# A decoder step with an expert FFN: best keys taken from PSUM in the query stage, and an elementwise stage without GpSimd

## The chip, the cores and the metric

One core of a Trainium2 chip runs the whole program. The metric is the device time of one execution in microseconds; the time of the kernel before is the median of three runs. The five engines are TensorE (PE, its weight loads PEld), VectorE (DVE), ScalarE (ACT), GpSimd (POOL) and SyncE (SP). SP issues DMAs on the hardware queue, POOL issues indirect gathers on the software queue; both feed the same 16 DMA engines.

## What is computed

1024 prompt tokens and 8 x 4 sample tokens go through one layer of width 1024. An input projection feeds two branches: sliding-window attention and an RWKV-7 recurrence. Both are lifted, gated, summed and projected to the residual. Then comes the expert FFN, which is the larger part of the time:

```
q = (xt @ w_query).reshape(PEER_BLOCK, PEER_HEADS, 2, D_KEY_HALF)
s = jnp.einsum("thcd,hcnd->thcn", q, sub_keys)          # 8 heads x 2 halves x 128 keys
sv, si = lax.top_k(s, PEER_TOPK)                        # 16 best keys of each half
cand_s = sv[:, :, 0, :, None] + sv[:, :, 1, None, :]    # 256 pairs
best_s, best_pos = lax.top_k(cand_s, PEER_TOPK)         # 16 best pairs: the experts
gate = softmax(best_s)
act = gelu(einsum("thkd,td->thk", expert_u[idx], xt))
y = einsum("thkd->td", gate * act, expert_v[idx])
```

Every token thus reads 8 x 16 rows of `expert_u` and of `expert_v`, 8 KB together. Ahead of the recurrence stands an elementwise part: decay, in-context learning rate `a`, normalised `kk`, and the products that the chunked recurrence needs.

```
kk = k * k_k;  kk = kk * rsqrt(max(sum(kk * kk), 1e-24))
k = k * (1.0 + (a - 1.0) * k_a)
```

## The kernel before, in words

**Two programs in one.** The *front* computes everything up to the scores, in five blocks of 1, 2, 2, 2 and 1 tiles of 128 tokens (the last block also holds the 32 sample tokens). The *experts* part gathers and sums. It goes by units: one unit is one head of one tile, 66 in all (64, and 2 that hold four heads of the sample tokens each). A unit takes 8 slots; in one slot two rows per token (2 x 1 MB) are gathered by POOL into a ring of 10 buffers (`fetch`, L2099), dotted with the token by DVE (L2225), weighted by ACT (L2285, L2291), and accumulated either by PE through a diagonal (ACT L2303, PE L2338) or by DVE (L2124), after which POOL may fetch into that buffer again. 528 slots in all.

**The order of the work.** Each engine runs one instruction stream, written out ahead of time. Every piece of the front yields a position (`START`, `lengths`: in each block norm, proj, att, el, ch, out, merge, op, qy; the last also datt and dec). `pace` and `reached` say which position the front has reached at which slot, with the slot at which each block's query stage starts its gathers fixed by `FETCHED`; `interleave` (L160) merges the two. So which slots stand in which stage is fixed. Block by block the query stage (qy) has slots 0 to 4, 46 to 61.5, 167 to 185.5, 293 to 315.5 and 426.5 to 450, the elementwise stage (el) of blocks 1 to 4 slots 20.5 to 23, 103 to 109, 227.5 to 234 and 354.5 to 360. Between stages that use the same SBUF or the same PSUM banks every engine adds one to a semaphore and waits for all five (`fenced`, L568 to L572), POOL and SP included.

**Query stage.** For each of 16 head halves PE makes the query (8 products, L1162), ACT copies it to SBUF (L1506), PE makes the scores into PSUM banks 2 and 3 of `front` (`score` L1143, product L1149), ACT copies them to `score_out` (`score` L1488, copies L1495 and L1498), and SP stores both halves of a head for each tile to `score_rows` in HBM (L763). SP waits for those stores at the fence (L771). SP also loads the query's weights (L613, four buffers of 512 KB) and at position 40 the next block's x columns (L620).

**Best keys.** SP loads a unit's scores back (`scores_sp`, `score_rows`, L2014 to L2033; it waits for the store to have landed, L2018, and for DVE to have used the buffer, L2024). DVE then takes five steps for each unit (`experts_dve`): `keys_first` (L2133: MAX8, FIND_INDEX8, MATCH_REPLACE8 on both halves), `keys_second` (L2150: MAX8 and FIND_INDEX8 on what is left, and the table of 256 sums), `pairs` (L2165), `ids_first` and `ids_second` (L2181 to L2204). `rankings` (L179) puts the steps one to a slot, no earlier than 9 slots ahead of the unit's first row, no more than AHEAD = 8 units ahead, not in el or ch, and not before position `scored(u) + 26`, where `scored` is the start of that head in its query stage. ACT turns the key numbers to float (`ids_cast`, L2263) and makes the exponentials (`exps`).

**Elementwise stage.** DVE: `kk` times its factor (L1693), one scan of the decays over all four column groups (L1698, its restarts given by a mask that POOL writes into `t_1`, L1934 and L1937), a maximum (L1701), a reciprocal and product (L1704, L1706), `a` times `kk` (L1711), two products with the inverse decay (L1715, L1717), and the bonus (L1720). POOL (`front_pool`, L1898): the mask, the ends of the decays (L1943), r times decay (L1945), the factor of k (L1949) and its product with k (L1953), times r_k (L1958), times r (L1961), decay times kk (L1964) with the starts copied over it (L1968). PE waits for L1961 before its last product (L796), ACT for L1953 before it overwrites k (L1403), DVE for L1953 and L1961. POOL's stream also holds the fetches, so both wait for each other in order.

## Time and profile before

| | us |
|---|---|
| median of 3 runs (3874.15 to 3884.37) | 3877.06 |
| the profiled execution | 3876.08 |
| its span in the profile | 3874.3 |
| PE, DVE, ACT, POOL busy | 2974.2, 2766.3, 1440.4, 1354.7 |
| DMA queues: gathers 1107.36 MB, SP's 270.07 MB | 70.4% and 18.7% of 16 engines' span |
| start of the query stages of blocks 0 to 4 | 231, 784, 1577, 2392, 3312 |
| start of the elementwise stages of blocks 1 to 4 | 493, 1159, 1983, 2824 |

The span is 1.8 us shorter than the execution's time; both come from the same execution. The granted clock of TensorE is 0.873 of full speed on average. A table by stretches gives for each the busy time of each engine and the mean share of time in which the 16 DMA engines were busy; a share near 1 says that the stretch could not have moved its bytes faster. An idle engine says nothing about the bound until it is known what it waits for.

### The profile page before, as it was taken

How to read it: one execution, taken by the hardware profiler on the slowest of the kernel's cores; microseconds unless marked ns; L12 is line 12 of the kernel's file. 1: busy time of each engine (PE TensorE's matmuls, PEld its weight loads, DVE VectorE, ACT ScalarE, POOL GpSimd, SP SyncE). 2: the span in 40 equal slices, each digit the busy share in tenths (PEclk: the TensorE clock that was granted, in tenths of full speed). 3: DMA queues.
4: the chain of work that ended last, by engine and by line, in shares of the span. 5: the costliest groups of instructions: out<-in, count | busy, mean ns of one | idle time of the engine just before them, and what ended most of it. 6: DMA issues, size and time to landing. Idle time of an engine off the chain costs nothing.

```text
span 3874.3 us, 51091 instructions
## 1 busy us (share of the span) xinstructions
PE 2974.2 (77%) x17733; PEld 1917.9 (50%) x17733; DVE 2766.3 (71%) x5576; ACT 1440.4 (37%) x3923; POOL 1354.7 (35%) x1218
## 2 busy tenths in 40 slices
PE   6867668977887897859778897767677877766666
PEld 5846456665534564537336574544244644432221
DVE  2324878567988788668878796778677785786676
ACT  3212433234464354324353452233443353333232
POOL 0011242132345432323354433334355432434442
PEclk8878779988889998979789998888888789989888
DMA  4377757899998999989889999999889799999998
GB/s 159 120 270 294 279 203 274 312 382 366 408 379 337 385 416 417 410 354 420 355 336 407 417 422 399 418 370 384 335 307 414 309 378 401 411 420 421 412 421 331
DMA packets 262995, 1380.68 MB, mean 356 GB/s; under 512 B 33913, under 2 KB 70521, under 8 KB 126402
## 3 DMA queue, kind: packets, MB, share of 16 engines
q0 software_dynamic: 152064, 1107.36, 70.4%
q1 hardware_dynamic: 110674, 270.07, 18.7%
q8 instruction: 140, 2.29, 0.2%
q14 instruction: 117, 0.96, 0.1%
HBM read 1345.64 MB, written 32.70 MB: 356 GB/s over the span
## 4 chain that ended last, share of the span: by engine, by line
PE 32%; DMA 29%; DVE 11%; issue 7%; ACT 3%; POOL 3%; SPq 2%; DVEq 0%; POOLq 0%; ACTq 0%
DMA ring<-in_uv_dram,expert_id 21%; PE acc L2338 11%; PE front L1107 5%; DMA weights_in<-in_w_all_dram 5%; PE front L815 4%; PE front L964 3%; DVE ring L2225 3%; PE front L1162 2%; DVE y_dve L2124 2%; PE front L1125 2%; POOL ring L2099 2%; DMA score_rows<-score_out 1%; PE front L796 1%; DMA s_unit<-score_rows 1%; DMA h_tile<-in_final_g_dram 1%
## 5 line engine op out<-in xcount | busy, mean ns | idle before, releaser
L2099 POOL DMA_INDIRECT ring<-in_uv_dram,expert_id x1056 | 1232.4, 1167 | 2358.5 <-PE acc L2338 1226.5
L2225 DVE CUSTOM_DVE_ANT_0 ring<-ring,h_tile 128x1024 f32<-128x1024 f32 x1056 | 1279.6, 1228 | 359.1 <-DMA ring<-in_uv_dram,expert_id 323.8
L2338 PE MATMUL acc<-ring,diag 128*128 128x512 f32 (+1 forms) x2472 | 1302.3, 668 | 296.3 <-ACT diag L2303 213.7
L2338 PEld LDWEIGHTS acc<-ring,diag 128*128 128x128 f32 (+1 forms) x2472 | 486.1, 208 | 897.5 <-issue 492.7
L2124 DVE SCALAR_TENSOR_TENSOR y_dve<-ring,weights,y_dve 128x1024 f32<-128x1024 f32 x429 | 550.5, 1283 | 43.3 <-ACT weights L2291 27.1
L2285 ACT ACTIVATE acts<-dots 128x2 f32<-128x2 f32 x528 | 107.2, 203 | 991.4 <-DVE dots L2225 981.5
L815 PE MATMUL front<-hT,weights_in 128*128 128x257 f32 (+6 forms) x1600 | 311.2, 352 | 36.0 <-DVE hT L1574 25.6
L1162 PE MATMUL front<-h2T,weights_in 128*128 128x256 f32 (+2 forms) x1280 | 266.5, 367 | 62.5 <-DMA weights_in<-in_w_all_dram 61.1
L815 PEld LDWEIGHTS front<-hT,weights_in 128*128 128x128 f32 (+2 forms) x1600 | 268.0, 192 | 91.8 <-DVE hT L1574 28.7
L1162 PEld LDWEIGHTS front<-h2T,weights_in 128*128 128x128 f32 x1280 | 232.3, 210 | 115.2 <-issue 92.3
L2303 ACT ACTIVATE diag<-ident,weights 128x128 f32<-128x128 f32 x593 | 221.4, 391 | 117.2 <-PE acc L2338 87.2
L2291 ACT ACTIVATE weights<-acts,gate 128x1 f32<-128x1 f32 x1056 | 254.1, 288 | 17.2
L1107 PE MATMUL front<-hT_again,weights_in 128*128 128x256 f32 (+2 forms) x1280 | 242.9, 347 | 9.6 <-DMA weights_in<-in_w_all_dram 7.6
L1107 PEld LDWEIGHTS front<-hT_again,weights_in 128*128 128x128 f32 x1280 | 214.1, 193 | 42.3 <-issue 16.3
L2285 ACT ACT_TABLE_LOAD x141 | 180.9, 1283 | 6.9 <-DVE dots L2225 4.4
L1125 PE MATMUL front<-weights_in,big 128*128 128x512 f32 (+1 forms) x288 | 145.7, 662 | 43.2 <-DMA weights_in<-in_w_all_dram 23.2
L1125 PEld LDWEIGHTS front<-weights_in,big 128*128 128x128 f32 (+1 forms) x288 | 56.4, 202 | 131.5 <-issue 81.1
L1289 ACT ACTIVATE praw<-front,bias 128x257 f32<-128x257 f32 (+5 forms) x70 | 30.5, 436 | 178.8 <-PE front L815 178.7
L1814 DVE TENSOR_TENSOR gated<-sig,front 128x256 f32<-128x256 f32 (+2 forms) x80 | 29.1, 372 | 83.3 <-PE front L1107 82.0
L2225 DVE DVE_READ_ACCUMULATOR2_ANT dots<- 128x1 f32 x1056 | 87.1, 82 | 0.0
L857 PE MATMUL front<-kT,qT 64*128 64x128 f32 x128 | 38.1, 394 | 63.6 <-DVE sc L1627 36.8
L2138 DVE MAX8 top_s<-s_unit 128x8 f32<-128x128 f32 x132 | 31.8, 282 | 72.6 <-DMA s_unit<-score_rows 72.3
(333 smaller groups left out, 3544.6 us busy)
## 6 DMA issues: line engine op xcount, KB each, us to landing
weights_in<-in_w_all_dram SPq DMA_DIRECT2D x340, 512.0 KB, 8.8
ring<-in_uv_dram,expert_id POOLq DMA_INDIRECT x1056, 11.9
s_unit<-score_rows SPq DMA_DIRECT2D x66, 128.0 KB, 10.2
score_rows<-score_out SPq DMA_DIRECT2D x64, 128.0 KB, 10.1
sub_keys<-in_sub_keys_dram SPq DMA_DIRECT2D x5, 1024.0 KB, 18.1
h_tile<-in_final_g_dram SPq DMA_DIRECT2D x9, 512.0 KB
x_rows<-in_x_dram SPq DMA_DIRECT2D x8, 512.0 KB, 11.2
x_rows<-x_rows SPq DMA_DIRECT2D x8, 512.0 KB, 7.7
```

The source lines that it names most:

```text
L815: z = mm(fb[0:rows, m % 4, lo:1 + N], w[:, k, 0:rows], self.hT[:, k, lo:1 + N], start=(k == 0), stop=(k == KT - 1))
L964: z = mm(out[h, half[k]], lhsT[h, half[k]], rhs[h, half[k]], start=start, stop=stop)
L1107: z = mm(fb[:, s % FB, 0:N], w[:, at + k, :], of[:, k, 0:N], start=(k == 0), stop=(k == count - 1))
L1125: z = mm(fb[0:n, 2 * tl + d, :], merged[:, k, tl * P:tl * P + n], w[:, d * 512:(d + 1) * 512], start=(k == 0), stop=(k == KT - 1))
L1162: z = mm(fb[:, hc % 2, 0:N], w[:, k, :], self.h2T[:, k, 0:N], start=(k == 0), stop=(k == KT - 1))
L2099: e.indirect_dma_start(out=self.ring[:, kk % RING, :], out_offset=None, in_=self.i["uv"], in_offset=bass.IndirectOffsetOnAxis(ap=self.idx[ ...
L2124: e.scalar_tensor_tensor(out=self.ya[:], in0=v, scalar=w, in1=self.ya[:], op0=ALU.mult, op1=ALU.add).then_inc(self.dve_acc, 1)
L2225: n = e.tensor_tensor_reduce(part, part, self.hrow[:, m % 2, :], 1.0, 0.0, ALU.mult, ALU.add, self.dot[:, z, k:k + 1])
L2285: ch(e.activation(self.act[:, z, ks], self.dot[:, z, ks], ACT.Gelu))
L2291: e.mul(self.wt[:, z, k:k + 1], self.act[:, z, k:k + 1], self.gate[:, z, k:k + 1]).then_inc(self.wt_by, 1)
L2303: e.mul(self.diag[:, (n - 1) % 4, 0:w], places[:], self.wt[:, z, k:k + 1]).then_inc(self.diag_by, 1)
L2338: z = e.matmul(self.acc[0:n, d, :], self.diag[:, (at - 1) % 4, 0:n], self.ring[:, kk % RING, D + d * 512:D + (d + 1) * 512], start=first, ...
```

## The change

Three parts. (1) The best keys are found in the query stage: DVE's five instructions per half read the scores from PSUM, for all units of a head together, after position 12 of the head; the stage no longer stores scores, nothing loads them, and `top_s` and `top_i` hold 16 units. PE's scores use banks 2 to 5 and wait for the keys of two heads back; in the last block one head back, with the sample tokens' scores of four heads gathered in banks 4 and 5. The ranking keeps three steps (`pairs`, with the table of sums at its head, `ids_first`, `ids_second`), no earlier than 8 slots ahead and from `keyed_at(u) + 3` on. (2) In the elementwise stage DVE takes POOL's operations, ACT the copies of the ends; the scan runs once per column group over a mask made at the start; the products r_k times ka times r are one fused instruction. (3) POOL keeps in the front its memsets at the start, the last block's shift columns and the decode stage, and is no longer at the fences (four engines wait for four).

The diff, cut to its core:

```diff
-STEPS = 5
+STEPS = 3
+TOPS = 2 * PH
 def scored(u):
-    q = block_of(u // PH)
-    return START[q]["qy"] + 10 * (u % PH if u < TILES * PH else HU * (u - TILES * PH + 1) - 1)
+    return block_of(u // PH), u % PH if u < TILES * PH else HU * (u - TILES * PH + 1) - 1
+def keyed_at(u):
+    q, h = scored(u)
+    return START[q]["qy"] + 10 * h + 13
-            due = SLOTS * u - 9 + n
+            due = SLOTS * u - 8 + n
             while slot < due and (stage_at(slot) in ("el", "ch") or u >= slot // SLOTS + AHEAD - 1
-                                  or reached(slot) < scored(u) + 26):
+                                  or reached(slot) < keyed_at(u) + 3):
...
-        e.wait_ge(self.fence, 5 * fence_no(q, phase))
+        e.wait_ge(self.fence, 4 * fence_no(q, phase))
...
     # front_sp
-                yield S["qy"] + 10 * h + 11
-                e.wait_ge(self.s_by, NHALF * q + 2 * h + 2)
-                for tl in range(tiles):
-                    src = self.sst[:, h % 2, tl, :, :].rearrange("p a k -> p (a k)")
...
-            for h in range(2):
-                e.wait_ge(self.s_out[h], 16 * self.stored(q, PH - 2 + h))
+    def score_bank(self, q, hc):
+        return 2 + hc % 2 if last(q) else 2 + hc % 4
     # front_pe
             def score(hc):
+                h, held = hc // 2, 1 if last(q) else 2
                 e.wait_ge(self.y_by, NHALF * q + hc + 1)
-                if hc >= 2:
-                    e.wait_ge(self.s_by, NHALF * q + hc - 1)
+                if h >= held:
+                    e.wait_ge(self.s_by, PH * q + h - held + 1)
...
     # front_act
+            e.wait_ge(self.el_act, 8 * q + 5)
+            for x, y in zip((self.cqs[:, :, 0:prompt(q) // CH], self.dcum[:]), self.ends(self.t_dec, q)):
+                ch(e.copy(x, y))
...
-            e.wait_ge(self.el_pool, 3 * q + 2)
+            e.wait_ge(self.el_key, 2 * q + 1)
             e.copy(k3, banks4).then_inc(self.el_act, 1)
...
     # front_dve, elementwise stage
-            e.tensor_tensor_scan(cu, t1, dec, 0.0, ALU.mult, ALU.add).then_inc(self.el_dve, 1)
+            for l in range(NP4):
+                n = e.tensor_tensor_scan(four(self.t_cu, N)[:, l, :], starts, four(self.t_dec, N)[:, l, :], 0.0, ALU.mult,
+                                         ALU.add)
...
+            yield S["el"] + 11
+            e.wait_ge(self.el_act, 8 * q + 5)
+            ch(e.tensor_tensor(rh1, dec, r1, ALU.mult))
             yield S["el"] + 15
...
             e.tensor_tensor(kk, kk, t0, ALU.mult).then_inc(self.el_dve, 1)
+            yield S["el"] + 18
+            e.wait_ge(self.el_act, 8 * q + 7)
+            for l in range(NP4):
+                ch(e.tensor_scalar(t13[:, l, :], a3[:, l, :], self.par[:, l, 3:4], self.omka[:, l:l + 1], ALU.mult,
+                                   ALU.add))
+            ch.settle()
+            ch(e.tensor_tensor(ka1, t1, k1, ALU.mult))
+            yield S["el"] + 22
+            ch.settle()
+            e.sem_inc(self.el_key, 1)
+            for l in range(NP4):
+                ch(e.scalar_tensor_tensor(out=t13[:, l, :], in0=ka3[:, l, :], scalar=self.par[:, l, 4:5], in1=r3[:, l, :],
+                                          op0=ALU.mult, op1=ALU.mult))
+            ch.settle()
+            e.sem_inc(self.el_key, 1)
+            yield S["el"] + 26
             e.wait_ge(self.el_dve, 5 * q + 4)
             ch(e.tensor_tensor(a, a, kk, ALU.mult))
-            yield S["el"] + 33
-            ch.settle()
-            e.wait_ge(self.el_pool, 3 * q + 3)
             ch(e.tensor_tensor(ka1, ka1, be1, ALU.mult))
+            ch(e.tensor_tensor(self.big[:, 1:W4], self.t_dec[:, 0:W4 - 1], self.t_kk[:, 1:W4], ALU.mult))
+            yield S["el"] + 30
             ch.settle()
             ch(e.tensor_tensor(be1, be1, a, ALU.mult))
+            for x, y in zip(self.starts(self.big, q), self.starts(self.t_kk, q)):
+                ch(e.tensor_copy(x, y))
...
     # front_dve, query stage
+            for h in range(PH):
+                units = [((FIRST_TILE[q] + tl) * PH + h, self.score_bank(q, 2 * h), tl * P) for tl in range(BLOCK_TILES[q])]
+                if last(q) and h % HU == HU - 1:
+                    units.append((TILES * PH + h // HU, 4, 0))
+                each = [(n % 2, u % TOPS, z, fb[:, bank + z, at:at + NKEY]) for n, (u, bank, at) in enumerate(units)
+                        for z in range(2)]
+                yield S["qy"] + 10 * h + 12
+                e.wait_ge(self.s_done, NHALF * q + 2 * h + 2)
+                for u, _, _ in units:
+                    if u >= TOPS:
+                        e.wait_ge(self.keys_used, u - TOPS + 1)
+                        e.wait_ge(self.sif_by, u - TOPS + 1)
+                for n, y, z, keys in each:
+                    ch(e.max(out=self.sv[:, y, z, 0:8], in_=keys))
+                ch.settle()
+                yield S["qy"] + 10 * h + 12.3
+                for n, y, z, keys in each:
+                    ch(e.max_index(out=self.si[:, y, z, 0:8], in_max=self.sv[:, y, z, 0:8], in_values=keys))
+                    ch(e.match_replace(out=self.kleft[:, n, z, :], in_to_replace=self.sv[:, y, z, 0:8], in_values=keys,
+                                       imm_value=-3.0e38))
+                ch.settle()
+                e.sem_inc(self.s_by, 1)
+                yield S["qy"] + 10 * h + 12.6
+                for n, y, z, keys in each:
+                    ch(e.max(out=self.sv[:, y, z, 8:16], in_=self.kleft[:, n, z, :]))
+                ch.settle()
+                yield S["qy"] + 10 * h + 12.9
+                for n, y, z, keys in each:
+                    ch(e.max_index(out=self.si[:, y, z, 8:16], in_max=self.sv[:, y, z, 8:16],
+                                   in_values=self.kleft[:, n, z, :]))
+                ch.settle()
+                e.sem_inc(self.keyed, 1)
...
     # experts_dve: keys_first and keys_second are gone
-        steps = (keys_first, keys_second, pairs, ids_first, ids_second)
+        steps = (pairs, ids_first, ids_second)
```

## Rows read from the trace of the kernel before

**Rows 1.** The page: busy times, and two DMA queues.
```profile
PE 2974.2 (77%) x17733; PEld 1917.9 (50%) x17733; DVE 2766.3 (71%) x5576; ACT 1440.4 (37%) x3923; POOL 1354.7 (35%) x1218
q0 software_dynamic: 152064, 1107.36, 70.4%
q1 hardware_dynamic: 110674, 270.07, 18.7%
```

**Rows 2.** Query stages: stretch, PE, PEld, DVE, ACT, POOL busy, PEclk, DMA share, GB/s.
```profile
231.00:324.00 93.00, 51.96 (x304) 45.99 (x304) 23.70 (x75) 14.54 (x54) 14.52 (x14) 0.74 0.73 286
784.00:901.00 117.00, 87.12 (x369) 67.36 (x369) 79.23 (x168) 35.09 (x113) 35.32 (x30) 0.88 0.99 393
1577.00:1720.00 143.00, 99.06 (x394) 71.82 (x393) 89.27 (x184) 36.17 (x125) 45.88 (x39) 0.87 0.96 392
2392.00:2552.00 160.00, 114.32 (x410) 78.56 (x409) 110.38 (x228) 42.94 (x149) 56.00 (x49) 0.85 1.01 416
3312.00:3450.00 138.00, 104.36 (x417) 66.17 (x416) 109.59 (x232) 41.36 (x161) 54.87 (x50) 0.89 1.02 421
```

**Rows 3.** The same, elementwise stages of blocks 1 to 4.
```profile
493.00:536.00 43.00, 20.15 (x44) 12.76 (x44) 32.66 (x35) 18.21 (x30) 26.65 (x22) 0.60 0.31 108
1159.00:1214.00 55.00, 37.55 (x100) 19.42 (x102) 41.02 (x49) 26.80 (x54) 35.15 (x28) 0.80 0.74 280
1983.00:2033.00 50.00, 37.01 (x87) 19.23 (x85) 37.57 (x44) 25.16 (x51) 32.93 (x29) 0.83 0.75 292
2824.00:2881.00 57.00, 34.40 (x92) 18.69 (x90) 31.17 (x49) 22.92 (x51) 30.75 (x33) 0.76 0.72 261
```

**Rows 4.** The waits: total us, times, longest us.
```profile
PE front L796 <- POOL el_t L1961: 54.8, 5, 14.7
PE front L1162 <- DMA weights_in<-in_w_all_dram: 61.1, 8, 21.5
DVE big L1715 <- POOL el_t L1961: 29.6, 5, 8.4
```

**Rows 5.** The waits of SP's DMA queue, same columns.
```profile
SPq L771 <- DMA score_rows<-score_out: 62.6, 5, 19.8
```

**Rows 6.** The timeline of DVE, unit 0: start us, us, instruction, idle before.
```profile
247.11 0.49 DVE L2138 MAX8 top_s<-s_unit 128x8 f32<-128x128 f32 x2 [19.00 <-DMA s_unit<-score_rows]
249.50 0.49 DVE L2154 MAX8 top_s<-s_left 128x8 f32<-128x128 f32 x2 [0.62 <-DVE s_left L2145]
250.47 0.29 DVE L2158 FIND_INDEX8 top_i<-top_s,s_left 128x8 uint32<-128x128 f32 x1
250.91 0.42 DVE L2161 TENSOR_TENSOR cand<-top_s 128x256 f32<-128x256 f32 x1
256.63 0.17 DVE L2201 SCALAR_TENSOR_TENSOR expert_id<-pick 128x16 uint32<-128x16 f32 x1
```

**Rows 7.** Busy time by stretches, the stretch with the busiest DVE.
```profile
2231.00:2328.00 97.00, 86.78 (x340) 64.92 (x338) 90.58 (x205) 49.34 (x104) 36.57 (x32) 0.94 1.02 422
```

**Rows 8.** The timeline of DVE, block 2's elementwise stage.
```profile
1162.44 1.14 DVE L1693 TENSOR_SCALAR el_kk<-mix_rk,pair_par 128x256 f32<-128x256 f32 x4
1202.21 2.94 DVE L1715 TENSOR_TENSOR big<-big 128x1024 f32<-128x1024 f32 x1 [7.47 <-POOL el_t L1961]
1205.19 1.23 DVE L1717 TENSOR_TENSOR big<-big,el_a 128x1024 f32<-128x1024 f32 x1
1208.62 1.22 DVE L1720 TENSOR_TENSOR mix_rk<-front,mix_v 128x1024 f32<-128x1024 f32 x1
```

**Rows 9.** The timeline of PE, the second score product of head 0.
```profile
238.48 0.39 PE L1149 MATMUL front<-sub_keys,queryT 128*128 128x128 f32 x2
```

**Rows 10.** Busy time by stretches, attention of block 3, decode.
```profile
1855.00:1983.00 128.00, 98.57 (x251) 47.50 (x251) 104.69 (x261) 61.12 (x194) 50.48 (x42) 0.79 0.90 358
2960.00:3156.00 196.00, 143.20 (x542) 88.97 (x543) 146.60 (x313) 66.84 (x205) 90.74 (x72) 0.80 0.89 349
```

**Rows 11.** The same, the first 10 us after block 3's query stage.
```profile
2552.00:2562.00 10.00, 7.78 (x24) 4.40 (x24) 9.36 (x20) 6.04 (x14) 3.59 (x3) 0.80 0.46 142
```

More of the change, by code:

```diff
@@ L197 @@
 RANKED = rankings()
-def scores_due(u):
-    slot = max(RANKED[u - 2][0] + 1.5, RANKED[u][0] - 2.0)
-    while reached(slot) < scored(u) + 12 and slot < RANKED[u][0] - 0.25:
-        slot += 0.25
-    return slot
 def late(s):
@@ L749, in stages_sp @@
                 e.dma_start(self.h2_d[row:row + n, :], self.h[0:n, tl % 2, :]).then_inc(self.rows_out[tl], 16)
[L750 to L766 removed]
+            if not last(q):
+                yield S["qy"] + 40
+                e.wait_ge(self.q_h, ends_tile(q))
+                e.wait_ge(self.q_turned, 2 * ends_tile(q))
+                for tl in range(tiles):
+                    e.wait_ge(self.rows_out[tl], 32 * stored_rows(tl, q))
+                x_columns(q + 1)
             yield S["qy"] + 81.5
@@ L1559, in front_dve @@
         ch.settle()
+        for lo, hi, every in ((0, NX, CH), (NX, NX + TS, NS)):
+            ch(e.memset(self.within[:, lo:hi].rearrange("p (c w) -> p c w", w=every)[:, :, 0], 0.0))
         ch(e.tensor_tensor(self.bmu[:], self.bias[:, 0:NSHIFT], self.omu[:], ALU.mult))
@@ L1909, in front_pool @@
             if last(q):
+                yield S["proj"]
                 e.wait_ge(self.sh_in, 16)
@@ L1921, in front_pool @@
                     e.tensor_copy(self.lastc[0:rows, m, 1:1 + NB], own[:, :, NS - 1]).then_inc(self.prev_by, 1)
-            yield from self.fenced(e, q, "np", S["proj"] + 64)
-            yield from self.fenced(e, q, "at", S["att"] + 32 * BLOCK_TILES[q] + 4)
-            if last(q):
-                yield from self.fenced(e, q, "da", S["datt"] + 28)
-            r3, k3, v3 = four(self.mrk, N, 0), four(self.mrk, N, 1), four(self.mv, N)
-            t1 = four(self.t_1, N)
-            W4 = NP4 * N
@@ L1944, in front_pool @@
-            yield S["el"] + 14
-            ch(e.tensor_tensor(rh1, self.t_dec[:, 0:W4], self.mrk[:, 0:W4], ALU.mult))
-            yield S["el"] + 18
-            e.wait_ge(self.el_act, 8 * q + 7)
-            for l in range(NP4):
-                ch(e.tensor_scalar(t1[:, l, :], four(self.t_a, N)[:, l, :], self.par[:, l, 3:4], self.omka[:, l:l + 1],
-                                   ALU.mult, ALU.add))
-            yield S["el"] + 22
-            ch.settle()
-            e.tensor_tensor(ka1, self.t_1[:, 0:W4], self.mrk[:, NP4 * NX:NP4 * NX + W4], ALU.mult
-                            ).then_inc(self.el_pool, 1)
@@ L1965, in front_pool @@
-            yield S["el"] + 40
-            ch.settle()
-            for x, y in zip(self.starts(self.big, q), self.starts(self.t_kk, q)):
-                ch(e.tensor_copy(x, y))
-            ch.settle()
-            e.wait_ge(self.el_pool, 3 * q + 3)
-            yield from self.fenced(e, q, "el", S["el"] + 43)
-            yield from self.fenced(e, q, "ch", S["ch"] + CT * BLOCK_TILES[q] + 2)
-            if last(q):
+                yield S["dec"]
+                e.wait_ge(self.fence, 4 * fence_no(q, "ch"))
@@ L2003, in experts_sp @@
     def experts_sp(self, e):
-        rows, scores = self.rows_sp(e), self.scores_sp(e)
-        a, b = next(rows, None), next(scores, None)
-        while a is not None or b is not None:
-            if b is None or (a is not None and a <= b):
-                yield a
-                a = next(rows, None)
-            else:
-                yield b
-                b = next(scores, None)
-    def scores_sp(self, e):
-        def score_rows(u):
-            if u < TILES * PH:
-                q, h = block_of(u // PH), u % PH
-                e.wait_ge(self.s_out[h % 2], 16 * self.stored(q, h))
-            else:
-                for z in range(2):
-                    e.wait_ge(self.s_out[z], 16 * self.stored(NBK - 1, HU * (u - TILES * PH) + 2 + z))
-            if u >= 2:
-                e.wait_ge(self.keys_used, u - 1)
-            e.dma_start(self.sc[:, u % 2, :, :].rearrange("p a k -> p (a k)"), self.s_d[u]
-                        ).then_inc(self.sc_in[u % 2], 16)
-        yield 0.0
-        score_rows(0)
-        yield 0.7
-        score_rows(1)
-        for u in range(2, NU):
-            yield scores_due(u)
-            score_rows(u)
+        yield from self.rows_sp(e)
     def rows_sp(self, e):
@@ L2163, in keys_second @@
                                sv[:, 1, :].unsqueeze(1).to_broadcast([P, TOPK, TOPK]), ALU.add))
-        def pairs(u):
             ch.settle()
+            e.sem_inc(self.keys_used, 1)
             if u:
```

154 lines of the change are left out of this document (39 added, 115 removed).

## The prediction

> **What bounds the kernel now.** I read the profile's page first. PE and VectorE (DVE) are busy 77% and 71% of the span, so neither answers by itself; the two DMA queues together hold the 16 engines 89% of it [rows 1]. The table by stretches then says where. In the query stages of blocks 1 to 4 the DMA share is 0.96 to 1.02 while DVE is busy 62% to 79% [rows 2]: these stages end when the transfers do. In the elementwise stages the share is 0.31 to 0.75 [rows 3]; there a chain of short steps sets the end, and the waits show GpSimd (POOL) in it: PE waits 54.8 us for its last product, DVE 29.6 [rows 4]. The waits of SP's queue show 62.6 us, in five pieces, at the end of the five query stages, for the last score stores to land [rows 5]; every other engine stands at the fence behind that. In stages with the DMA full this cost little, since ten fetches were under way.
>
> **The change, part by part.** Two engines bear on each stretch: the DMA, which is relieved, and DVE, which is loaded. I count both and take the larger.
>
> Score traffic. 66 loads and 64 whole stores of 128 KB go, and 8 stores of 32 KB. The hardware queue spends 18.7% of 3874.3 us on 270.07 MB [rows 1], 2.68 us a MB, so 0.35 us for one of 128 KB. With them go SP's waits for stores, for ScalarE's (ACT's) copies and for DVE's release of the score buffer, behind which weight loads stood.
>
> Keys in the query stage. One unit's key steps ran from 247.11 to 250.76; less the gaps between its batches (0.62 the longest, 0.9 in all) that is 2.74 us of DVE [rows 6]. They are not new work, they are moved: before, a unit's five steps stood in five slots, wherever the ranking put them; now all units of a block stand in its query stage. For blocks 1, 2 and 3 that is 16 units, 43.8 us; for block 4, 8 + 2 units, 27.4 us. What stood there before goes: by the table of rankings 3, 3, 4 and 4 units, 8.2, 8.2, 11.0 and 11.0 us.
>
> Less visible is the ranking. With three steps to a unit in place of five, and admitted 10 positions earlier after a head, pairs and ids of more units fall into the same slots until the lead of AHEAD stops them. Worked out over the slots of the four stages (46 to 61.5, 167 to 185.5, 293 to 315.5, 426.5 to 450), the two rules give 2.3, 2.3, 3 and 4 units before, and 4.7, 5, 6 and 7 after. A unit's pairs and ids take 5.7 us, from 250.91 to 256.80 less the gaps [rows 6]: 13.5, 15.3, 17 and 17 us more.
>
> So DVE's work in the four stages becomes
> block 1: 79.2 - 8.2 + 43.8 + 13.5 = 128.3 us (the stage now takes 117),
> block 2: 89.3 - 8.2 + 43.8 + 15.3 = 140.2 (143),
> block 3: 110.4 - 11.0 + 43.8 + 17 = 160.2 (160),
> block 4: 109.6 - 11.0 + 27.4 + 17 = 143.0 (138) [rows 2].
> The DMA's work falls by 19, 19, 20 and 14 transfers' worth to 109, 131, 153 and 133 us. DVE is now above it in all four. No engine is busy all of a stretch; the fullest DVE stretch I found has 90.58 of 97 us, 0.93 [rows 7]. 571.7 / 0.93 = 615, against 558: **+57 us**. The ends: share 1 gives +14, share 0.83 gives +131. I take 0.93, the nearest row.
>
> The new wait in there: DVE waits once a head for both scores, written half a position after PE's order to make them. Behind it stand dots and accumulations; ACT's weights, then PE's accumulation, then POOL's next fetch wait for those. PE in turn waits for the keys of two heads back (one back in block 4), which is early enough.
>
> PSUM as a source. DVE's read of PSUM costs nothing extra in these rows: the 128x1024 product from `front` took 1.22 us, the one from SBUF 1.23 [rows 8]. I take zero; for 128 columns no row shows it. The Trainium skill, "VectorE: DVE Perf Modes", section "The TRN2 errata — SBUF-src ops pay a fixed extra latency per instruction", speaks against this change: it gives 58 cycles of fixed cost from SBUF and 120 from PSUM at 0.96 GHz; as an estimate from that page, 65 ns on each of six instructions of a unit, 58 units, about 23 us more, which would bring the sum to about 3867.
>
> Block 0's query stage. The second score stands at 238.9 us, the first MAX8 at 247.11 [rows 6, 9]: 8.2 us of store and load go before the first fetch. At its end go some 12.5 us (62.6 / 5) of landing [rows 5], less 2.7 for the last head's keys. DVE has room there (23.7 of 93), the DMA less (0.73) [rows 2]: **-16 us** of 18. Ends 8 and 20.
>
> Score loads elsewhere: 50 x 0.35 = 17.5 us of DMA; most lies in full stretches: **-15**. Ends 0 and 17.5.
>
> Elementwise stages. DVE takes over one 128x1024 product for each of rh, ka and al (1.23 each), four scales (1.14), four fused products of a quarter's width (I estimate a third of a whole one, 0.41 each) and small copies: some 6.6 us at 1024 columns [rows 8]. The scan in four pieces adds tenths. It gets back what POOL's overlap cost it: the same product took 2.94 us beside POOL and 1.23 alone [rows 8], 3 to 5 us a stage. What goes is the waiting on POOL; the idle time of DVE that it does not explain stays. Blocks 1 to 4: 43 to 39, 55 to 48, 50 to 46, 57 to 47 (in the last, POOL also comes late to the fence) [rows 3]; block 0, three. **-28 us**. Ends 0 (other links late) and -45. Next late is DVE itself: its reciprocal, then its own queue of dots. ACT's copies of the cumulated ends are covered by its idle half there.
>
> Elsewhere. Attention, decode attention and decode stages hold 4, 4 and 5 units' keys now; in block 3's attention DVE was busy 105 of 128 us, and there and in decode the DMA was idle 10% and 11%, 34 us [rows 10]; block 2's attention is alike, with less idle. With 2.7 us a unit gone, and rankings moved ahead, I take 26. After block 3's query stage the DMA share is 0.46 for 10 us, the ring emptied during the stall [rows 11]: -5. **-31**. Ends 0 and -47. POOL no longer stands at fences, and fetches go as the ring frees.
>
> At nothing: the mask made once at the start (under the first loads), the square's other target, ACT's 80 dropped score copies (ACT had room), the waits for keys and ids 16 units back.
>
> **Sum**: 57 - 16 - 15 - 28 - 31 = -33, from the profiled execution's 3876.1: 3843. The median of the runs is 1.0 above that execution, too little to add.
>
> **The rivals.**
> A, faster: DVE keeps nearly full (share 0.99, +19 in place of +57), as ACT, PE and SP have less in these stages: 3805. If I overcounted DVE by 8%, the DMA bounds them again (526 us, -32): 3754. For it: weights come in step once SP doesn't wait. Against: no stretch above 0.93.
> B, the elementwise gain isn't there: DVE's added 6.6 us stand in the chain where POOL's did, and only 5 us come: 3866. Against: POOL's waits are 84 us in all, its operations twice as long.
> C, reads of PSUM cost: if each of a unit's six instructions on PSUM (0.28 us) took a quarter more, 58 x 6 x 0.07 / 0.93 = 26 us: 3869. Against: [rows 8]. The Trainium skill's "VectorE: DVE Perf Modes" points this way, with the figure given above.
> D, slower: the new wait couples DVE to PE. PE waited 61.1 us, up to 21.5 at once, for weights in query stages [rows 4], because they queue behind the next block's x columns. Before, dots went on; now DVE stands too. 18 us a block in blocks 1 to 4 makes 615 into 687: 3915. It decides from a DVE share of 571.7 / 648 = 0.88 downward. Against: part of these waits came from SP's waiting for stores, and goes.
> That the change doesn't do what it says I give nothing: no score array in DRAM is left, and POOL's front keeps only the last block's small parts.
>
> **How the numbers follow.** Forecast 0.44, A 0.20, B 0.10, C 0.10, D 0.16. A measurement can tell 0.3%, some 12 us. Faster by more: 0.9 of the forecast, A, half of B, a third of C: 0.68. Within: 0.16. Slower: D, 0.16. The range leaves out the lowest part of A and the upper half of D: 3775 to 3890.
>
> **What would show it.** Right: query stages of blocks 1 to 4 longer, together near 615 us, DVE share about 0.93 and DMA share under 0.95 in them; elementwise stages near 39, 48, 46 and 47; first fetch near 250; no wait of SP at a query stage's end. Wrong: query stages no longer than now with the DMA full (A); DVE waiting for scores over 15 us a block (D); key instructions over 0.33 us (C); elementwise stages as long as now (B).

## The result, and the profile after

The changed kernel takes 3867.8 us, median of 7 runs (3865.2 to 3882.1); the kernel before took 3878.8 in the 7 runs beside them. The ratio is 0.9975, 95% interval 0.9963 to 0.9987: 0.25% faster, some 11 us, where 3843 was forecast. It is inside the range, on the right side, and a third of the size.

The profiled execution took 3882.1 us (span 3880.2), the slowest of the seven. A second profile of the same kernel (e0 below) has a span of 3874.0; where stages are added up, that one is used. First the page, busy times and the two queues [rows 1]:

```profile
PE 2990.0 (77%) x17733; PEld 1925.6 (50%) x17733; DVE 2777.9 (72%) x5655; ACT 1424.1 (37%) x3840; POOL 1256.6 (32%) x1135
q0 software_dynamic: 152064, 1107.36, 71.2%
q1 hardware_dynamic: 91570, 252.76, 17.5%
```

The second queue moved 17.3 MB less and POOL is busy 98 us less; over the whole span little else shows, PE and DVE are within 16 us of before. Busy times by stretches, query stages of blocks 0 to 4 [rows 2], with the columns of that group:

```profile
226.00:304.00 78.00, 48.45 (x304) 42.78 (x304) 42.14 (x177) 11.53 (x39) 13.53 (x14) 0.80 0.82 307
773.00:908.00 135.00, 94.48 (x369) 69.63 (x369) 121.56 (x410) 33.16 (x105) 34.22 (x30) 0.87 0.86 330
1569.00:1722.00 153.00, 103.20 (x391) 72.05 (x389) 134.24 (x434) 37.77 (x124) 40.10 (x40) 0.87 0.91 365
2391.00:2567.00 176.00, 118.75 (x408) 78.63 (x406) 155.52 (x473) 44.55 (x145) 50.02 (x48) 0.85 0.92 368
3309.00:3455.00 146.00, 105.84 (x412) 66.25 (x410) 129.60 (x337) 44.02 (x140) 54.83 (x47) 0.86 0.99 393
```

The last column but one tells the story of blocks 1 to 3: the DMA share, 0.96 to 1.01 before, is 0.86 to 0.92, and DVE (third busy time) holds 0.88 to 0.90 of the stretch. The bound seems to have changed hands there; e6, e7 and e8 put that to the test. In block 4 DVE holds 0.89, but the DMA share is still 0.99, where under 0.95 was forecast. This last stretch is cut at 3455: block 4's query stage has no mark at its end, and DVE's last key searches run to 3468. The elementwise stages of blocks 1 to 4 [rows 3]:

```profile
484.00:525.00 41.00, 20.29 (x44) 12.75 (x44) 35.81 (x45) 20.17 (x33) 8.71 (x6) 0.56 0.38 131
1169.00:1212.00 43.00, 37.07 (x90) 18.82 (x88) 38.48 (x52) 26.85 (x54) 16.70 (x15) 0.84 0.86 339
1990.00:2035.00 45.00, 33.98 (x89) 16.95 (x87) 39.08 (x53) 29.01 (x58) 15.77 (x14) 0.92 0.95 371
2832.00:2876.00 44.00, 33.08 (x90) 18.19 (x88) 32.88 (x58) 24.44 (x56) 16.82 (x14) 0.81 0.86 314
```

They are 2, 12, 5 and 13 us shorter, with POOL's busy time halved. The waits [rows 4, 5], total us, times, longest:

```profile
PE acc L2262 <- DVEq L563: 60.7, 6, 19.7
DVE best_s L2090 <- ACT exp_s L2196: 35.0, 8, 7.6
DVE top_s L1851 <- PE front L1134: 30.9, 3, 14.5
PE front L1134 <- DVEq L1859: 29.7, 8, 6.1
```

No wait of SP for score stores is left. In its place PE stands at the fence that ends the query stage until DVE's queue gets there (first line): 19.7, 19.7 and 13.2 us of it lie at the ends of the stages of blocks 1, 2 and 3. The second line is new. The third is the wait that rival D needed: 10.3 and 14.5 us of it lie in block 0's stage, 6.1 in block 1's, none in those of blocks 2 to 4. The fourth is PE's wait for the keys before it writes those banks again: 25.6 us of it, in 6 waits, lie in block 4's stage, which the prediction had as "early enough"; in blocks 1 to 3 there is none.

The stages side by side. A stage runs from the first record of its first instruction to that of the next stage, so the lengths are worked out from the trace's starts. The column of block 4 holds its query stage and all that comes after it, "all else" holds all stages not named, the other attention stages included, and the spans are those of the profiled executions.

| kernel | query 0 | 1 | 2 | 3 | 4 to the end | elementwise, 5 | attention 1 | all else | span | median |
|---|---|---|---|---|---|---|---|---|---|---|
| before | 93.3 | 117.2 | 142.7 | 160.1 | 562.0 | 230.4 | 71.1 | 2497.4 | 3874.3 | 3877 to 3879 |
| changed (e0) | 77.7 | 134.5 | 154.0 | 176.5 | 570.8 | 196.5 | 79.4 | 2484.5 | 3874.0 | 3869.9 |
| e1 | 91.7 | 122.7 | 142.8 | 159.9 | 563.2 | 196.1 | 70.8 | 2501.8 | 3849.0 | 3850.3 |
| e2 | 77.6 | 135.1 | 154.5 | 175.5 | 573.5 | 229.9 | 79.4 | 2468.0 | 3893.6 | 3894.5 |
| e3 | 92.8 | 118.5 | 137.3 | 152.8 | 559.0 | 229.5 | 72.1 | 2486.0 | 3848.0 | 3851.7 |
| e4 | 94.5 | 120.7 | 142.6 | 159.9 | 561.5 | 230.1 | 70.9 | 2491.0 | 3871.2 | 3870.6 |
| e5 | 79.4 | 119.5 | 131.4 | 157.2 | 560.5 | 193.0 | 71.0 | 2495.3 | 3807.3 | 3808.5 |
| e6 | 77.8 | 128.1 | 145.2 | 166.3 | 562.7 | 196.4 | 79.6 | 2478.4 | 3834.4 | 3831.5 |
| e7 | 83.2 | 157.5 | 178.0 | 199.4 | 589.2 | 195.1 | 80.4 | 2481.5 | 3964.3 | 3956.9 |
| e8 | 80.0 | 112.9 | 132.0 | 151.6 | 558.0 | 194.6 | 71.3 | 2502.4 | 3802.9 | 3790.3 |
| e9 | 78.1 | 135.1 | 154.4 | 176.5 | 572.7 | 195.1 | 75.2 | 2466.8 | 3853.9 | 3859.2 |
| e10 | 80.1 | 119.7 | 131.2 | 156.5 | 559.4 | 230.6 | 71.9 | 2491.5 | 3841.0 | 3840.8 |
| e11 | 94.4 | 120.5 | 141.8 | 159.8 | 562.0 | 230.5 | 70.8 | 2491.5 | 3871.4 | 3879.3 |

The line of e11 gives the scatter of "all else": that kernel is as fast as before (ratio 1.0006), and the column still differs by 6. So by e0 the query stages of blocks 1 to 4 cost 54 us more, block 0's 16 less, the elementwise ones 34 less, and everything else together 5 less, not 46. The two spans lie 0.3 us apart and the medians 8, so up to 8 us of gain isn't in this sum; even if all of it belonged to "everything else", that would be 13. Why so little came there is the question that the experiments had to answer.

### The profile page after: what moved, and what is told of

Its sections match the earlier page's. It is cut to its first block and busy times, and to the rows that moved or that the text cites. A ratio compares the mean times of both kernels' runs of the same rounds, so it can differ in the third digit from the quotient of the medians.

```text
span 3880.2 us, 50602 instructions
## 1 busy us (share of the span) xinstructions
PE 2990.0 (77%) x17733; PEld 1925.6 (50%) x17733; DVE 2777.9 (72%) x5655; ACT 1424.1 (37%) x3840; POOL 1256.6 (32%) x1135
## 5 line engine op out<-in xcount | busy, mean ns | idle before, releaser
L2044 POOL DMA_INDIRECT ring<-in_uv_dram,expert_id x1056 | 1219.4, 1155 | 2576.7 <-PE acc L2262 1206.7
L1146 PE MATMUL front<-h2T,weights_in 128*128 128x256 f32 (+2 forms) x1280 | 260.4, 361 | 15.1 <-DMA weights_in<-in_w_all_dram 13.7
L1088 PE MATMUL front<-hT_again,weights_in 128*128 128x256 f32 (+2 forms) x1280 | 241.6, 346 | 10.3 <-DMA weights_in<-in_w_all_dram 8.3
L1106 PEld LDWEIGHTS front<-weights_in,big 128*128 128x128 f32 (+1 forms) x288 | 56.3, 203 | 136.0 <-issue 79.7
L838 PE MATMUL front<-kT,qT 64*128 64x128 f32 x128 | 39.4, 405 | 72.0 <-DVE sc L1600 46.7
L1134 PE MATMUL front<-sub_keys,queryT 128*128 128x128 f32 (+1 forms) x288 | 51.7, 295 | 50.6 <-DVEq L1859 29.7
```

The lines of the kernel that those rows point to most:

```text
L1088: z = mm(fb[:, s % FB, 0:N], w[:, at + k, :], of[:, k, 0:N], start=(k == 0), stop=(k == count - 1))
L1106: z = mm(fb[0:n, 2 * tl + d, :], merged[:, k, tl * P:tl * P + n], w[:, d * 512:(d + 1) * 512], start=(k == 0), stop=(k == KT - 1))
L1134: z = mm(out, self.qTq[:, hc % 2, tl * P:tl * P + size(tl)], self.sk[:, hc, :], start=True, stop=True)
L1146: z = mm(fb[:, hc % 2, 0:N], w[:, k, :], self.h2T[:, k, 0:N], start=(k == 0), stop=(k == KT - 1))
L2044: e.indirect_dma_start(out=self.ring[:, kk % RING, :], out_offset=None, in_=self.i["uv"], in_offset=bass.IndirectOffsetOnAxis(ap=self.idx[ ...
```

## The experiments

Each kernel was timed in 5 rounds (e7 in 3) beside the kernel before, whose median was 3876.7 to 3878.1; ratios are against that.

**e0, e1 and e2: do the parts add up?** e0 is the changed kernel unchanged. e1 takes over the elementwise stage, and POOL out of the fences:

```diff
-        e.wait_ge(self.fence, 5 * fence_no(q, phase))
+        e.wait_ge(self.fence, 4 * fence_no(q, phase))
...
-            e.wait_ge(self.el_pool, 3 * q + 1)
-            e.tensor_tensor_scan(cu, t1, dec, 0.0, ALU.mult, ALU.add).then_inc(self.el_dve, 1)
+            for l in range(NP4):
+                n = e.tensor_tensor_scan(four(self.t_cu, N)[:, l, :], starts, four(self.t_dec, N)[:, l, :], 0.0, ALU.mult,
+                                         ALU.add)
```

e2 takes over all the rest of the diff and keeps the old elementwise stage.

> The changed kernel itself once more, on the chip and against the runs that the other two of this call are compared with: 3861 to 3875 us.

> Only the elementwise part of the change (and POOL out of the fences); scores still go through HBM and keys are found where the ranking puts them. Theory T (the parts are independent; the elementwise stages gave their 35 us, the query stages of blocks 1 to 4 cost about 55 because VectorE is the bound there, block 0's gives 16, and nothing is gained elsewhere): the five elementwise stages 21 to 24, 42, 43, 45 and 45 us, the whole 30 to 35 us faster, 3844 to 3849 us. Rival R (what a faster stage gives is taken back by the stages behind it, by the ring of fetches or VectorE's queue): elementwise stages as short, but the whole under 15 us faster, above 3864. The prediction's own term was -28.

> Only the other part: keys found from PSUM in the query stage, no score array in HBM, the denser ranking; the elementwise stage is the old one with POOL. Theory T: query stage of block 0 near 78 us, those of blocks 1 to 4 longer by 9 to 18 each, VectorE's share in them 0.88 to 0.90, attention and decode stages as before; slower than before by 22 to 40 us, 3900 to 3918. The prediction's terms for this part (57 - 16 - 15 - 31 = -5) give 3874. Rival R (parts not additive, the elementwise part gave back what it had won): about -11 + 15, near 3883.

e0: 3869.9 us, ratio 0.9975 (0.9966 to 0.9985). e1: 3850.3, 0.9927 (0.9913 to 0.9941), 27 us faster. e2: 3894.5, 1.0045 (1.0031 to 1.0059), 17 us slower. -27 and +17 make -10 (the changed kernel: -8 to -11): the parts add up, and rival R falls. The whole of e1 gained less than its elementwise stages, 27 against 34; its trace has 5.5 us more in block 1's query stage, but e4 and e11 show 3 there as well. The interval of e1 runs from 23 to 34 us, so it isn't even sure that something is lost behind the stages. The other part alone made the kernel slower. Theory T had put it at 22 to 40, the prediction's terms at -5; the 17 measured are nearer to T, a little short of its range.

**e3 and e11: what did the score loads cost?** Both start from the kernel before. e3 leaves 64 of 66 loads out; all units are searched in the scores of the first two. e11 keeps every load where it stands, lands it in buffers that nobody reads, and searches the same old scores; SP also waits for the load two before to have landed, so that no two write one buffer at a time.

```diff
 # e3
-        for u in range(2, NU):
-            yield scores_due(u)
-            score_rows(u)
...
-            e.wait_ge(self.sc_in[z], 16 * (u // 2 + 1))
+            e.wait_ge(self.sc_in[z], 16)
```

```diff
 # e11
-            e.dma_start(self.sc[:, u % 2, :, :].rearrange("p a k -> p (a k)"), self.s_d[u]
+            e.dma_start(self.sc[:, u % 2 + 2 * (u > 1), :, :].rearrange("p a k -> p (a k)"), self.s_d[u]
...
-            e.wait_ge(self.sc_in[z], 16 * (u // 2 + 1))
+            e.wait_ge(self.sc_in[z], 16)
```

> The kernel before with 64 of its 66 loads of scores left out; keys of all units are found in the scores of the first two, so ids and gates are not the right ones, all else is there. 64 x 0.35 us = 22 us of DMA work and SP's waits for the stores and for VectorE's release go. The prediction's terms: 15 us outside the query stages, 5 in them, 3859 us. Theory T (loads were hidden in stages whose end another chain sets, or the DMA engines had room): under 6 us faster, 3873 to 3879.

> The kernel before with all its score loads kept, at their places in SP's queue and with its waits, but from unit 2 on they land in two buffers that nobody reads: VectorE searches the scores of the first two units again (so the ids are not the right ones) and waits for no load. Leaving the loads out gave 25.4 us. Theory V (that gain was VectorE's waiting for loads: 53 us in 5 waits besides the first, in the trace of before): 3850 to 3860 here too. Theory M (it was the traffic on the DMA engines and in the queue of weight loads: 22 us of transfers): no faster than before by more than 6, 3871 to 3879. The prediction's terms were for traffic alone.

e3: 3851.7 us, 0.9936 (0.9922 to 0.9949), 25 us faster; theory T, as put there, is wrong. e11: 3879.3, 1.0006 (0.9994 to 1.0018), no difference. DVE's wait for scores, before and in e11 (total us, times, longest; about 19 us of each is the first unit's):

```profile
DVE top_s L2138 <- DMA s_unit<-score_rows: 72.3, 6, 19.1
DVE top_s L2140 <- DMA s_unit<-score_rows: 24.9, 2, 18.9
```

So the loads cost 25 us by standing in SP's queue (the transfers, and SP's waits ahead of them; the two aren't told apart here), not by DVE's waiting for them. The prediction's price (22 us of DMA for 64 loads, 20 of it showing) was about right. Where it shows is the point. Query stages of blocks 1 to 3 in e3, busy time by stretches:

```profile
782.00:900.00 118.00, 86.63 (x369) 66.97 (x369) 79.28 (x168) 34.35 (x112) 37.50 (x30) 0.88 0.97 388
1571.00:1709.00 138.00, 97.91 (x394) 71.47 (x394) 89.91 (x184) 36.37 (x125) 43.34 (x39) 0.88 0.99 405
2382.00:2535.00 153.00, 112.73 (x410) 75.84 (x409) 110.56 (x228) 42.78 (x148) 55.21 (x49) 0.89 1.02 417
```

They stay full (0.97 to 1.02) and are 5 and 7 us shorter in blocks 2 and 3; with block 4, 14 of the 26 us of span lie in the query stages, where the changed kernel can hardly have them, as DVE ends those of blocks 1 to 3. Elsewhere it is 11, of which the scatter may be 6.

**e4: what is relief of DVE worth in attention and decode?** The kernel before, with the key searches of the 19 units ranked there left out:

```diff
+        def relieved(u):
+            return u > 1 and stage_at(RANKED[u][0]) in ("att", "datt", "dec")
...
-            for half in range(2):
+            for half in range(0 if relieved(u) else 2):
                 ch(e.max(out=sv[:, half, 0:8], in_=sc[:, z, half, :]))
```

> The kernel before with the key searches of the 19 units that stand in attention, decode attention and decode stages left out (their ids come from the unit before them, so the output is not the right one): 19 x 2.7 = 52 us of VectorE's work go there, nothing is added anywhere. The prediction's term was -26 for this relief: 3853 us, attention stages of blocks 1 to 4 shorter by 2, 5, 5 and 5 us and the decode stage by 5 or more. Theory T: VectorE doesn't set the end of these stages (their own chain and the DMA do), 3873 to 3879, each of these stages within 2 us of before.

3870.6 us, 0.9983 (0.9972 to 0.9994): 6.5 us for 52 us of work. Attention of block 1 before and in e4, then of blocks 2 and 3 in e4, by stretches:

```profile
422.00:493.00 71.00, 40.92 (x120) 23.66 (x119) 64.55 (x133) 40.90 (x107) 19.64 (x17) 0.61 0.66 246
423.00:494.00 71.00, 37.91 (x120) 22.07 (x118) 62.20 (x117) 41.12 (x108) 19.77 (x18) 0.64 0.66 246
1045.00:1164.00 119.00, 95.69 (x249) 46.14 (x249) 91.57 (x193) 67.43 (x196) 45.13 (x40) 0.84 0.94 373
1857.00:1987.00 130.00, 100.53 (x254) 50.17 (x255) 95.90 (x199) 60.83 (x194) 49.55 (x42) 0.80 0.92 360
```

DVE is busy 95.9 us in block 3's in place of 104.7 [rows 10], and the stage takes 130 us in place of 128. In block 1's DVE was busy 0.91 of the stretch, and 2.3 us less of its work made it no shorter. What ends these stages isn't DVE's amount of work.

**e5 and e10: the ranking alone.** e5 is the changed kernel with the three steps of a unit in the last three of the five slots that they had before; e10 is the same with the old elementwise stage.

```diff
-        for n in range(STEPS):
+        for n in range(STEPS + 2):
             slot += 1
-            due = SLOTS * u - 8 + n
+            due = SLOTS * u - 9 + n
...
-                                  or reached(slot) < keyed_at(u) + 3):
+                                  or reached(slot) < keyed_at(u) + 13):
...
-        out.append(steps)
+        out.append(steps[2:])
```

> The changed kernel with one thing undone: a unit's pairs and ids stand in the slots where the kernel before had them, so 2.3 to 3 units' worth of them (5.7 us each, 63 us in all) leave the query stages of blocks 1 to 4 and some leave the first half of block 1's attention. Theory T (VectorE's queue sets these stages, and VectorE's work is cheap elsewhere, as the relief run showed: 52 us taken away gave 6.5): query stages of blocks 1 to 4 shorter by 10 to 13 each until the DMA bounds them (about 122, 142, 164, 140), block 1's attention 8 shorter; in all 35 to 50 us faster than the changed kernel, 3818 to 3833. Rival W (these stages are set by the wait between TensorE and VectorE at each head, not by the amount of work): under 15 faster, above 3853.

> Keys found from PSUM and no score array in HBM, with pairs and ids in the old slots and the old elementwise stage: the kernel before with the keys' place alone changed. Theory T (the parts add up: 3808 with the new elementwise stage, which alone gave 27): 3828 to 3842, 35 to 49 us faster than before; query stages of blocks 1 to 4 near 120, 132, 157 and 136 in place of 117, 143, 160 and 138. The prediction's terms for this part, without the 63 us of ranking work: 571.7 - 63 = 509 us of VectorE's work, which at 0.93 is 547, 11 less than before; -11 - 16 - 15 - 31 = -73, 3804. Rival Y (the old slots help only beside the new elementwise stage): above 3855.

e5: 3808.5 us, 0.9816 (0.9801 to 0.9831): 59 us below the changed kernel, more than theory T's 35 to 50. e10: 3840.8, 0.9901 (0.9885 to 0.9916), 54 below e2; the new elementwise stage is worth 32 here and 27 in e1. Query stages of blocks 1 to 3 in e5:

```profile
766.00:886.00 120.00, 93.05 (x369) 68.91 (x370) 110.86 (x373) 30.52 (x99) 34.25 (x30) 0.88 0.93 366
1552.00:1684.00 132.00, 101.11 (x395) 72.46 (x393) 119.22 (x389) 30.71 (x108) 44.17 (x39) 0.90 0.99 408
2350.00:2507.00 157.00, 113.56 (x409) 77.31 (x408) 138.85 (x424) 38.13 (x133) 52.59 (x49) 0.87 0.99 406
```

DVE has 11, 15 and 17 us less to do than in the changed kernel, the stretches are 15, 21 and 19 us shorter, and the DMA is full again in blocks 2 and 3 (0.99; 0.93 in block 1). Block 1's attention falls from 79 to 71: the dense ranking had put pairs and ids into it too. In these stages the time gained exceeds the work removed by about a third, and why is open. Worked out from the starts as above, normalization and projection of block 3 also fall back, from 140.3 us in e0 to 133.7 (136.0 in e10, 139.9 in e2, 134.1 before): another 4 to 7 us that the dense ranking had cost outside the query stages.

**e9: is it the new wait?** The changed kernel, dense, with two buffers for the best pairs:

```diff
-        self.bs = sb("best_s", P, TOPK)
+        self.bs = sb("best_s", P, 2, TOPK)
...
-            if u:
-                e.wait_ge(self.exp_by, u)
-            ch(e.max(out=self.bs[:, 0:8], in_=self.cand[:]))
+            if u > 1:
+                e.wait_ge(self.exp_by, u - 1)
+            ch(e.max(out=self.bs[:, u % 2, 0:8], in_=self.cand[:]))
```

> The changed kernel, dense ranking kept, with two buffers for a unit's best pairs, so that VectorE's pairs of one unit no longer wait for ScalarE's exponentials of the unit before (35.0 us in 8 waits in the changed kernel's trace, none with the old slots). Theory T (the dense ranking costs by the work that it puts into VectorE's full stages): these waits lie in projection and attention stages, where time of VectorE is cheap; under 10 us faster than the changed kernel, block 1's attention perhaps 4 shorter, query stages as they were. Rival X (the dense ranking costs by this new wait between VectorE and ScalarE): 20 to 35 us of the 59 come back, 3833 to 3848.

3859.2 us, 0.9955 (0.9939 to 0.9971), 11 us below e0, just outside what T gave and well short of X. The query stages are those of the changed kernel to within 2 us; block 1's attention is 4 shorter; the wait for `exp_s` is gone from the list. So the wait was real, about a fifth of the ranking's cost, and lay outside the query stages.

**e6, e7 and e8: is DVE the bound there?** e6 changes which engine accumulates in query stages; e7 repeats the first MAX8 batch of each head; e8 is e5 and e6 together.

```diff
 # e6, e8
-         "op": "pe dve pe dve pe dve pe dve", "qy": "pe dve pe dve pe dve pe dve",
+         "op": "pe dve pe dve pe dve pe dve", "qy": "pe pe dve pe pe pe dve pe",
```

```diff
 # e7
-                for n, y, z, keys in each:
-                    ch(e.max(out=self.sv[:, y, z, 0:8], in_=keys))
-                ch.settle()
+                for _ in range(4):
+                    for n, y, z, keys in each:
+                        ch(e.max(out=self.sv[:, y, z, 0:8], in_=keys))
+                    ch.settle()
```

> The changed kernel with more of the accumulations in query stages given to TensorE: VectorE has 11, 9, 11, 11 fewer in place of half of them, so 40 x 1.28 = 51 us less in VectorE, 40 x 1.4 = 56 more in TensorE (busy then 105 of 125 us, 118 of 142, 136 of 163). Theory T: query stages of blocks 1 to 4 shorter by 8 to 10 each, 30 to 40 us faster, 3828 to 3838. Rival W: under 15 faster. Rival P (TensorE and ScalarE's diagonals become the wait for the ring): no faster or slower.

> The changed kernel with the first MAX8 batch of each head made four times: 6 more instructions of 0.285 us for each of 58 units, 86 us more VectorE work in the query stages of blocks 1 to 4 and 14 in block 0's. Theory T (VectorE bounds these four): they grow by 86 to 98 us in all, block 0's by 0 to 14; 3955 to 3980. Rival W (a tenth of VectorE's time there is waiting, and takes up work): they grow by less than 60.

> The changed kernel with both: old slots for pairs and ids, and accumulations given to TensorE in query stages: 114 us of VectorE's work out of the four stages, VectorE's work then 105, 112, 130, 108 us against the DMA's 116, 139, 162, 143. Theory T: the DMA bounds them again, as before the change, near 120, 141, 163, 142; 45 to 65 us faster than the changed kernel, 3803 to 3823, below the kernel before by 55 to 75. Rival W: within 20 us of the changed kernel.

e6: 3831.5 us, 0.9874 (0.9857 to 0.9890), 36 below the changed kernel. (By the table of owners the four stages lose 7, 10, 12 and 11 accumulations of DVE; the four figures in the expectation were wrong, their sum of 40 was used.) e7: 3956.9, 1.0201 (1.0185 to 1.0216). Its query stages of blocks 1 to 4, the last cut off after 140 us:

```profile
780.00:937.00 157.00, 99.91 (x368) 71.97 (x368) 142.90 (x506) 33.15 (x103) 33.80 (x30) 0.82 0.75 283
1592.00:1770.00 178.00, 110.45 (x394) 76.28 (x392) 157.08 (x532) 37.77 (x124) 43.39 (x40) 0.81 0.82 320
2435.00:2634.00 199.00, 122.89 (x409) 81.19 (x407) 176.95 (x570) 44.70 (x146) 52.28 (x48) 0.82 0.83 326
3375.00:3515.00 140.00, 92.56 (x377) 59.51 (x375) 123.77 (x334) 38.01 (x122) 48.12 (x43) 0.84 0.92 372
```

DVE's work grew by 21 to 23 us in each of blocks 1 to 3, the stages by 23, 24 and 23, while the DMA share fell to 0.75. One us of DVE's work added is one us of time there. The added searches stand where TensorE waits for the keys, so this alone wouldn't part DVE's load from the coupling that rival W names; but in the trace of e7 PE never waits for keys in blocks 1 to 3, and DVE waits once for scores, 6.0 us. So rival W falls for these blocks. In block 4 it isn't excluded, as PE waits 39.4 us for keys there. e6 takes out accumulations, which stand in no such wait. Its blocks 1 to 3:

```profile
773.00:901.00 128.00, 98.49 (x393) 71.54 (x393) 114.66 (x405) 35.75 (x110) 34.90 (x31) 0.93 0.91 354
1557.00:1703.00 146.00, 115.01 (x431) 78.32 (x430) 125.74 (x428) 42.05 (x135) 47.35 (x41) 0.92 0.96 391
2369.00:2535.00 166.00, 127.78 (x454) 83.51 (x453) 142.65 (x463) 49.28 (x158) 54.74 (x50) 0.94 0.98 397
```

DVE's busy time is 7, 9 and 13 us less, and the stages are 6, 9 and 10 us shorter: nearly the same price, until the DMA is full. That point is e8, 3790.3 us, 0.9772 (0.9759 to 0.9786), its blocks 1 to 3:

```profile
771.00:884.00 113.00, 96.71 (x393) 71.30 (x394) 103.60 (x369) 32.72 (x104) 37.24 (x31) 0.94 0.99 393
1552.00:1684.00 132.00, 112.91 (x430) 78.88 (x428) 107.22 (x378) 35.17 (x118) 42.68 (x39) 0.93 1.01 410
2345.00:2497.00 152.00, 128.50 (x455) 83.89 (x454) 126.56 (x415) 43.04 (x146) 56.13 (x50) 0.93 1.02 417
```

The DMA share is 0.99 to 1.02 and block 2 is no shorter than in e5, where it was full already. The expectation had 45 to 65 us below the changed kernel; it is 77. e8 beats both kernels: 87 us below before.

## Why the prediction was right or wrong

The kernel became faster by 11 us, not 33. The terms inside the query stages and the elementwise stages came about as forecast; the step that failed is the gain outside them, put at 46 us and measured at 5.

**Query stages of blocks 1 to 4, +57: measured +54, by two errors that cancel.** DVE's work was put at 571.7 us and measured 540.9 (121.56 + 134.24 + 155.52 + 129.60); the share was put at 0.93 and measured 0.887 (540.9 of 610). Block 4's part is cut short in these figures: up to its last key searches it is 142.3 us of 159.4, where 143.0 was forecast, which makes the work 553.6 in all and the share 0.888. So the forecast of the work was 3% too high, by 7, 6 and 5 us in blocks 1 to 3, and 2.9 of each is the keys (40.9 us for 16 units, not 43.8). That the time matches is luck in that sense. The bound did move to DVE in blocks 1 to 3, as argued, and e7 shows the price of its work to be one; in block 4 the DMA stayed full beside it, and the +8.8 us counted for it include all that follows the stage. The prediction's grounds for 0.93 were weak too: "No engine is busy all of a stretch" doesn't hold for PE, with 97.00 of 97 us from 1746 to 1843 before, and DVE was busy 93.06 of 97 us, 0.96, from 2201 to 2298. The share lies at rival D's turning point of 0.88, but not by D's mechanism: DVE waited for scores 30.9 us in 3 waits, 24.8 of it in block 0, and 6.1 us in blocks 1 to 4 together. In block 2's stage it still waits for fetches; the group of the dots there, idle time behind the second bar:

```profile
L2146 DVE CUSTOM_DVE_ANT_0 ring<-ring,h_tile 128x1024 f32<-128x1024 f32 x40 | 47.9, 1221 | 14.6 <-DMA ring<-in_uv_dram,expert_id 13.1 <-DVE top_i L1866 0.9 <-DVE expert_id L2122 0.4
```

The term of the ranking, "2.3, 2.3, 3 and 4 units before, and 4.7, 5, 6 and 7 after", was 63 us of work in it, 68 of time at 0.93. Undone alone it gave 67 (e5 against e0) to 72 (e10 against e2) in these columns, and 59 and 54 in the kernel's time: about right, and the largest single cost of the change that could be undone by itself.

**Block 0's query stage, -16: measured -15.6.** The first fetch:

```profile
244.32 1.10 POOL L2044 DMA_INDIRECT ring<-in_uv_dram,expert_id  x1 [243.00 <-DVEq L2125]
```

It starts 17.9 us after the stage does (226.4); the forecast had "near 250".

**Elementwise stages, -28: measured -34 in the stages, -27 in the time of the kernel (e1).** Block 2's went to 43 where 48 was said, the others within 3. With the old slots the same part is worth 32 (e5 against e10). The term was right within what the runs can tell.

**"Score loads elsewhere: -15" and "Elsewhere: -31": the steps that failed.** Together -46; measured -5, with a scatter of some 6 (-13 if all that the spans don't show belongs here). The largest term in it, 26 us for DVE's relief in attention and decode, rested on DVE's being busy 105 of 128 us in one of them and on the DMA's idle 34 us, and counted both as time to be had. e4 removed 52 us of that work alone and gave 6.5. A busy share of 0.82, or 0.91 in block 1's attention, doesn't say that an engine's queue sets the end; e7, in stages with 0.88 to 0.90, shows what it looks like when it does. The loads were priced rightly as a whole (e3, e11), but over half of their gain lay in stages that the same change handed to DVE; outside, 11 us at most came. Against this stands what the prediction didn't have: the denser ranking lengthened block 1's attention by 8 us, half of it by DVE's new wait for ScalarE's exponentials (e9), and block 3's normalization and projection by 4 to 7 (e5, e10). The refill after block 3's query stage (-5) did come: normalization and projection behind it take 119.8 us in e0 and 117.5 to 121.2 in every other kernel with the keys in the query stage, against 126.0 before and 126.0 to 126.4 in e1, e4 and e11. Part of it may be the loads, as e3 has 122.9.

**The rivals.** A: no, the DMA share fell in blocks 1 to 3, and DVE's work was overcounted by 3%, not 8. B: no, the elementwise stages are 34 us shorter. D: no, as said; PE's waits for weights in query stages, which it was built on, nearly went: 61.1 us in 8 waits before [rows 4], and in the changed kernel a single one of 13.7 us, in block 0's stage. C: no; the prices of the same searches from PSUM (`front`) and from SBUF (`keys_left`), groups by form, mean ns behind the comma:

```profile
L1855 DVE FIND_INDEX8 top_i<-top_s,front 128x8 uint32<-128x128 f32 x132 | 38.4, 291 | 0.0
L1866 DVE FIND_INDEX8 top_i<-top_s,keys_left 128x8 uint32<-128x128 f32 x132 | 35.4, 285 | 0.0
L1851 DVE MAX8 top_s<-front 128x8 f32<-128x128 f32 x132 | 29.9, 285 | 32.4 <-PE front L1134 30.9 <-DVE expert_id L2122 1.4
L1862 DVE MAX8 top_s<-keys_left 128x8 f32<-128x128 f32 x132 | 29.5, 282 | 4.7
```

3 and 6 ns apart. The Trainium skill, "VectorE: DVE Perf Modes", section "The TRN2 errata — SBUF-src ops pay a fixed extra latency per instruction", gives fixed costs from SBUF and from PSUM that differ by 62 cycles, 65 ns at the 0.96 GHz that it gives; the trace of this kernel doesn't agree for these searches, and the 23 us estimated from that page didn't come.

**What stays open.** Why the old slots give a third more time than DVE work in the query stages (11, 15 and 17 us of work against 15, 21 and 19 of time). What ends block 4's query stage, where DVE, the full DMA and PE's wait for keys stand side by side. And which link ends the attention stages: the experiments show that it isn't DVE's load, not what it is.

## What to carry to other kernels

Before counting relief of an engine as time, take that work out alone, in the stage where it is to pay: in attention and decode, with DVE busy 0.73 to 0.91, 52 us paid an eighth; in query stages with 0.88 to 0.90 and the DMA below full all was paid. The busy share alone didn't tell them apart. A gain priced in a stage that the same change hands to another engine can't be counted again. And when the sum holds one large cost that is separable, here 63 us of work from a new ranking rule, forecast and try the change without it first: the parts were worth -27, -37 and +54, and shipped together they hid in one -11.

## What the runs showed of the hardware that was not expected

Searches of 128 columns (MAX8, FIND_INDEX8) cost the same from PSUM as from SBUF to within 6 ns of 290. And 64 loads of 128 KB that nobody reads cost as much as those that are waited for, 25 us, against 22 worked out from their share of the queue: in this kernel the loads were paid for in full, while DVE's waiting for them, 72.3 us in 6 waits before and 24.9 in 2 in e11, cost nothing that could be measured.
